# Expert 0's rows by one-hot products, a store waited for one stage later, and the last value pages split over two engines

## What was changed

Three things. In stage two SyncE issues the last four pages of slot 2 on a semaphore of their own, and GpSimd only those of slot 3. The store of the samples' states signals a semaphore that outlives the stage, the stage no longer waits for it, and stage three waits for it ahead of the one load that overwrites the stored buffer, which is moved behind the loads of expert 1's up weights. In stage four the rows of expert 0 come from `h2r` in SBUF by six matmuls with the one-hot columns and a copy by ScalarE; there is no gather for turn 0, the bias products of turn 0 stand behind the down biases, and five working buffers lie in `h2r`.

```diff
--- before.py
+++ after.py
@@ -98,6 +98,7 @@
 
 def build(nc, i, o, ctx, stop):
     S = Sems(nc)
+    states_out = nc.alloc_semaphore("states_out")
 
     def sb(name, shape, dt=F32, c=ctx):
         return c.enter_context(nc.sbuf_tensor(name, shape, dt))
@@ -829,13 +830,13 @@
             nc.scalar.activation(t_[:, 0:416], bk[:, 0:416], ACT.Copy)
             nc.scalar.activation(t_[0:16, 416:432], bk[0:16, 416:432], ACT.Copy).then_inc(S["fcopy"], 1)
 
-        def value_pages(eng, b2, s):
+        def value_pages(eng, b2, s, landed=None):
 
             for j in range(4):
                 page = eng.value_load(pts[0:1, bass.ds(b2 * 16 + (s * 4 + j), 1)], min_val=0,
                                       max_val=i["cache_v"].shape[1] - 1)
                 eng.dma_start(kc[:, s, j], cv[bass.ds(page, 1)].rearrange("o t x -> t (o x)")).then_inc(
-                    S[f"vslot{s}_in"], 16)
+                    S[landed or f"vslot{s}_in"], 16)
 
         @block.sync
         def _(sp):
@@ -851,13 +852,15 @@
                 for s in (0, 1):
                     sp.wait_ge(S[f"vslot{s}_used"], b2)
                     value_pages(sp, b2, s)
+            sp.wait_ge(S["vslot2_used"], 3)
+            value_pages(sp, 3, 2, "vslot2_last")
             sp.wait_ge(S["scan_S"], 3)
             sp.dma_start(o["delta_prompt"][0, 0].rearrange("h k v -> k h v"), St[:, :, :]).then_inc(S["stored2"], 16)
             sp.wait_ge(S["sS_done"], 8)
 
             sp.wait_ge(S["vslot3_in"], NS // 2 * 64)
-            sp.dma_start(o["delta_sample"][0].rearrange("b h k v -> k (b h) v"), sS).then_inc(S["stored2"], 16)
-            sp.wait_ge(S["stored2"], 32)
+            sp.dma_start(o["delta_sample"][0].rearrange("b h k v -> k (b h) v"), sS).then_inc(states_out, 16)
+            sp.wait_ge(S["stored2"], 16)
 
             sp.wait_ge(S["pa_in"], 16)
 
@@ -899,9 +902,8 @@
                         b2 = 1 if h == 4 else 2
                         pool.wait_ge(S[f"vslot{s}_used"], b2)
                         value_pages(pool, b2, s)
-            for s in (2, 3):
-                pool.wait_ge(S[f"vslot{s}_used"], 3)
-                value_pages(pool, 3, s)
+            pool.wait_ge(S["vslot3_used"], 3)
+            value_pages(pool, 3, 3)
 
         @block.scalar
         def _(act):
@@ -1097,7 +1099,10 @@
                 for n in range(NPAGE):
                     slot = 2 * (b % 2) + n // 4
                     if n % 4 == 0:
-                        pe.wait_ge(S[f"vslot{slot}_in"], (b // 2 + 1) * 64)
+                        if (b, slot) == (7, 2):
+                            pe.wait_ge(S["vslot2_last"], 64)
+                        else:
+                            pe.wait_ge(S[f"vslot{slot}_in"], (b // 2 + 1) * 64)
                     a = n % 4
                     last = mm(bank[VB][32 * a:32 * a + 32, :], stage[b % 2][:, 32 * n:32 * n + 32], kc[:, slot, n % 4],
                               start=b % 4 == 0 and n < 4, stop=b % 4 == 3 and n >= 4)
@@ -1507,9 +1512,11 @@
             sp.dma_start(wr[:, :, :], i["w_router"][0].rearrange("(k p) n -> p k n", p=P)).then_inc(S["wr_in"], 16)
             sp.dma_start(brt[:, :], i["b_router"].to_broadcast([P, NEXP])).then_inc(S["wr_in"], 16)
 
-            for j, e in ((1, 0), (4, 1)):
-                for h in range(2):
-                    load_half(sp, j, e, h)
+            load_half(sp, 1, 0, 0)
+            for h in range(2):
+                load_half(sp, 4, 1, h)
+            sp.wait_ge(states_out, 16)
+            load_half(sp, 1, 0, 1)
             sp.wait_ge(S["mixed"], 2 * KT)
             for h in range(2):
                 load_half(sp, 0, 0, h)
@@ -1720,19 +1727,18 @@
     lcol = sb("lcol", [P, 2], c=blk4)
     rowf = sb("rowf", [P, T], c=blk4)
     comb = sb("comb", [P, T], c=blk4)
-    xg = sb("xg", [P, 512], c=blk4)
     xT = sb("xT", [P, 4, P], c=blk4)
-    g1 = sb("g1", [P, 512], c=blk4)
     sig = sb("sig", [P, 512], c=blk4)
-    u1 = sb("u1", [P, 512], c=blk4)
-    hT2 = sb("hT2", [P, 4, P], c=blk4)
-    ysb = sb("ysb", [P, 512], c=blk4)
     bgu = sb("bgu", [2 * NEXP, D], c=blk4)
     pick = sb("pick", [2 * NEXP, NEXP], c=blk4)
     sel = sb("sel", [2 * NEXP, SLOTS], c=blk4)
     hi64 = sb("hi64", [P, 1], c=blk4)
     bdn = sb("bdn", [NEXP, D], c=blk4)
     weT = sb("weT", [NEXP, T], c=blk4)
+
+    late = [h2r[:, t // 2, 512 * (t % 2):512 * (t % 2) + 512] for t in range(5)]
+    xg, g1, u1, ysb = late[:4]
+    hT2 = late[4].rearrange("p (a b) -> p a b", a=4)
     rowi = sig[:, :].bitcast(I32)[:, 0:T]
     LATE = [(4, 5), (2, 6), (3, 7)]
 
@@ -1790,14 +1796,12 @@
                     bounds_check=2 * T - 1, oob_is_err=False).then_inc(S["xg_in"], 16)
 
             pool.wait_ge(S["h2_stored"], 48)
-            pool.wait_ge(S["xg_zero"], 1)
             nc.gpsimd.iota(rowi, [[2, T]], -NOROW, 0).then_inc(S["rowi"], 1)
-            gather(0)
             n = turns(pool)
             with pool.Fori(0, n) as turn:
                 pool.wait_ge(S["xgT_full"], turn + 1)
                 gather(turn + 1)
-            pool.wait_ge(S["xg_in"], n * 16 + 16)
+            pool.wait_ge(S["xg_in"], n * 16)
 
         @block.tensor
         def _(pe):
@@ -1848,26 +1852,43 @@
                               start=True, stop=True)
                 return last
 
+            def first_rows():
+
+                pe.wait_ge(S["oh"], 1)
+                for t in range(3):
+                    n = COUNT[t]
+                    for a in range(2):
+                        last = mm(bank[2][64 * a:64 * a + 64, :], oh[0:n, t, a], h2r[0:n, t, 512 * a:512 * a + 512],
+                                  start=t == 0, stop=t == 2)
+                last.then_inc(S["first_rows"], 1)
+
+            first_rows()
             lists(0, 0)
             for t in range(3):
                 n = COUNT[t]
-                last = tr(bank[6][0:NEXP, P * t:P * t + n], dest[0:n, t, :, 1], ident[0:n, 0:n])
+                last = tr(bank[3][0:NEXP, P * t:P * t + n], dest[0:n, t, :, 1], ident[0:n, 0:n])
             last.then_inc(S["weT_full"], 1)
-            pe.wait_ge(S["bgu_in"], 32)
-            biases(0)
-
             def expert(turn, j, before, rows=combine):
 
-                pe.wait_ge(S["xg_in"], (turn + 1) * 16)
+                if rows is down_biases:
+                    pe.wait_ge(S["first_in"], 1)
+                else:
+                    pe.wait_ge(S["xg_in"], turn * 16)
                 for t in range(4):
                     last = tr(bank[6][:, P * t:P * t + P], xg[:, :].rearrange("p (c t) -> p t c", t=4)[:, t], ident[:, :])
                 last.then_inc(S["xgT_full"], 1)
                 lists(turn + 1, (turn + 1) % NEXP)
+                if rows is down_biases:
+                    pe.wait_ge(S["weT"], 1)
+                    pe.wait_ge(S["bdn_in"], 16)
                 if rows is combine:
                     pe.wait_ge(S["down_evac"], turn)
                     pe.wait_ge(S["comb_set"], turn)
                     pe.wait_ge(S["added2"], turn)
                 rows(0, (4, 5)).then_inc(S["comb0"], 1)
+                if rows is down_biases:
+                    pe.wait_ge(S["bgu_in"], 32)
+                    biases(0)
                 pe.wait_ge(S["xT"], turn + 1)
                 product("gate", 0, xT, j, before)
                 pe.wait_ge(S["added0"], turn + 1)
@@ -1885,8 +1906,6 @@
                 product("down", 3, hT2, j + 2, before)
 
             n = turns(pe)
-            pe.wait_ge(S["weT"], 1)
-            pe.wait_ge(S["bdn_in"], 16)
             expert(0, 0, 0, down_biases)
             expert(1, 3, 0)
             with pe.Fori(0, rounds(pe)) as five:
@@ -1902,6 +1921,8 @@
         @block.scalar
         def _(act):
             nc.scalar.preload_act_table(ACT.Sigmoid)
+            act.wait_ge(S["first_rows"], 1)
+            nc.scalar.activation(xg, ps(2, P, 512), ACT.Copy).then_inc(S["first_in"], 1)
             with act.Fori(0, turns(act)) as turn:
                 act.wait_ge(S["gate_evac"], turn + 1)
                 nc.scalar.activation(sig[:, :], g1[:, :], ACT.Sigmoid, scale=1.702).then_inc(S["sig"], 1)
@@ -1927,7 +1948,6 @@
 
             def tokens(k):
                 dve.wait_ge(S["idx_full"], k + 1)
-                dve.wait_ge(S["xg_in"], k * 16)
                 tt(idx[:, :], bank[7][:, 0:1], hi64[:, :], ALU.add).then_inc(S["idx"], 1)
 
             def columns():
@@ -1947,7 +1967,6 @@
                 cp(sel[:, :], pick[:, bass.ds(e, 1)].to_broadcast([2 * NEXP, SLOTS])).then_inc(S["sel"], 1)
 
             onehot(0, 0)
-            nc.vector.memset(xg[:, :], 0.0).then_inc(S["xg_zero"], 1)
             nc.vector.memset(hi64[0:64, :], float(NOROW)).then_inc(S["hi64"], 1)
             nc.vector.memset(hi64[64:P, :], float(NOROW + 1)).then_inc(S["hi64"], 1)
             for n in range(2):
@@ -1960,7 +1979,7 @@
             dve.wait_ge(S["rowi"], 1)
             cp(rowf[:, :], rowi).then_inc(S["rowf"], 1)
             dve.wait_ge(S["weT_full"], 1)
```

(4 more changed lines are left out.)

## What the kernel has to compute

```python
def _layer(x, ...):
    h = _rmsnorm(x, g_mix)
    ... = _split_cols(jnp.einsum('btd,de->bte', h, w_in))
    ...                                   # causal conv, gated delta rule -> o_a, S_new
    ...                                   # forgetting attention over k_all, v_all -> o_f
    mixed = jax.nn.sigmoid(gate_a) * (o_a @ p_a) + jax.nn.sigmoid(gate_f) * (o_f @ p_f)
    x = x + mixed @ w_o
    y = _moe(_rmsnorm(x, g_ffn).reshape(B * T, D_MODEL), w_router, ...)
    x = x + y.reshape(B, T, D_MODEL)

# samples attend to 8 pages of 128 past tokens each
k_past = cache_k[l][page_table].reshape(Bd, -1, H_F, HD_F)
v_past = cache_v[l][page_table].reshape(Bd, -1, H_F, HD_F)

# _moe: top 4 of 32 experts, D_MODEL = D_EXP = 1024
def expert(args):
    xi, e = args
    gate = jnp.minimum(xi @ w_gate[e] + b_gate[e], SWIGLU_LIMIT)
    up = jnp.clip(xi @ w_up[e] + b_up[e], -SWIGLU_LIMIT, SWIGLU_LIMIT)
    return ((up + 1.0) * gate * jax.nn.sigmoid(SWIGLU_ALPHA * gate)) @ w_down[e] + b_down[e]
```

## Baseline

| | before |
|---|---|
| time, median of 3 | 1438.82 us (1435.9 to 1439.2) |
| profiled execution, own time | 1436.86 us |
| its span, granted TensorE clock | 1435.2 us, 0.961 |
| busy: PE, PEld, DVE, ACT, POOL | 1329.9, 628.7, 541.4, 178.6, 89.2 us |
| moved by DMA | 484.68 MB, mean 338 GB/s |
| GB/s in slices of 35.9 us, from 502 us on | 298, then 425 to 428 to the last but one |
| last instruction of stage two (DVE) | ends at 401.7 us |
| store of the samples' states, issue to landing | 9.4 us |

### Profiler output for the unedited kernel

How to read it: one execution, slowest core, us unless ns; L and a number is a source line. 1 busy time by engine, 2 the same in 40 slices (tenths; PEclk the granted TensorE clock), 3 DMA queues, 4 the chain that set the end, 5 groups by cost and what they waited for, 6 DMA issues and landing times.

```text
span 1435.2 us, 17337 instructions
## 1 busy us (share of the span) xinstructions
PE 1329.9 (93%) x6540; PEld 628.7 (44%) x6540; DVE 541.4 (38%) x1149; ACT 178.6 (12%) x403; POOL 89.2 (6%) x129
## 2 busy tenths in 40 slices
PE   7999998978889699999999999999999899998997
PEld 6775888964365433333333333333333233332332
DVE  3523976737521522323333332233223232232323
ACT  2334113115300100000000000000000000000000
POOL 0000003402200000000000000000000000000000
PEclk9999997997879689999999999999999999999999
DMA  7523983013798579999999999999999999999996
GB/s 229 208 80 106 360 274 135 31 44 120 243 330 345 207 298 426 425 426 427 426 427 428 427 427 427 426 428 427 428 426 428 427 428 427 427 427 428 427 428 250
DMA packets 72928, 484.68 MB, mean 338 GB/s; under 512 B 12045, under 2 KB 16661, under 8 KB 48176
## 3 DMA queue, kind: packets, MB, share of 16 engines
q1 hardware_dynamic: 57252, 449.72, 76.0%
q10 hardware_dynamic: 10356, 21.17, 4.2%
q0 software_dynamic: 5280, 13.25, 2.8%
HBM read 482.35 MB, written 5.92 MB: 340 GB/s over the span
## 4 chain that ended last, share of the span: by engine, by line
PE 37%; DMA 26%; DVE 3%; issue 0%; ACT 0%; DVEq 0%; POOLq 0%; ACTq 0%
PE bank L1831 30%; DMA wgx<-in_w_up 6%; DMA wux<-in_w_up 6%; DMA wd<-in_w_up 6%; DMA wg<-in_w_up 3%; DMA wu<-in_w_up 3%; PE bank L1841 2%; PE bank L1821 2%; PE bank L1881 1%; DVE u L1986 1%; DVE u L1983 1%; PE bank L1812 1%; PE bank L1863 1%; PE bank L1847 1%; DMA xg<-h_dram,idx 0%
## 5 line engine op out<-in xcount | busy, mean ns | idle before, releaser
L504 PE MATMUL bank<-hT,wg 128*128 128x280 f32 x640 | 156.7, 405 | 1.1 <-DVE hT L633 1.1
L1942 DVE TENSOR_TENSOR xr<-xr,bank 128x512 f32<-128x512 f32 (+1 forms) x198 | 126.2, 678 | 30.9 <-PE bank L1841 27.3
L504 PEld LDWEIGHTS bank<-hT,wg 128*128 128x128 f32 x640 | 122.5, 193 | 31.4 <-DVE hT L633 1.2
L1969 DVE COPY xT<-bank 128x512 f32<-128x512 f32 x32 | 22.1, 691 | 224.7 <-PE bank L1863 224.7
L1841 PE MATMUL bank<-ysb,comb 64*128 64x512 f32 (+1 forms) x384 | 105.3, 626 | 0.8 <-ACT ysb L1912 0.8
L1831 PE MATMUL bank<-wg,xT 128*64 128x512 f32 x416 | 94.7, 607 | 5.6 <-DMA wg<-in_w_up 5.6
L1831 PE MATMUL bank<-wgx,xT 128*64 128x512 f32 x416 | 92.8, 596 | 5.5 <-DMA wgx<-in_w_up 5.5
L1831 PE MATMUL bank<-wu,xT 128*64 128x512 f32 x416 | 92.8, 596 | 5.1 <-DMA wu<-in_w_up 5.1
L1831 PE MATMUL bank<-wux,xT 128*64 128x512 f32 x416 | 92.8, 596 | 4.8 <-DMA wux<-in_w_up 4.6
L1983 DVE TENSOR_SCALAR u<-bank 128x512 f32<-128x512 f32 x32 | 22.1, 691 | 185.4 <-PE bank L1831 185.4
L1976 DVE TENSOR_SCALAR g<-bank 128x512 f32<-128x512 f32 x32 | 22.1, 691 | 185.4 <-PE bank L1831 185.4
(11 more groups left out here) (433 smaller groups left out, 1568.6 us busy)
## 6 DMA issues: line engine op xcount, KB each, us to landing
wu<-in_w_up SPq DMA_DIRECT2D x14, 2048.0 KB, 37.2
wux<-in_w_up SPq DMA_DIRECT2D x14, 2048.0 KB, 40.4
wg<-in_w_gate SPq DMA_DIRECT2D x14, 2048.0 KB, 38.2
wgx<-in_w_gate SPq DMA_DIRECT2D x14, 2048.0 KB, 40.2
wd<-in_w_down SPq DMA_DIRECT2D x14, 2048.0 KB, 38.6
wg<-in_w_down SPq DMA_DIRECT2D x14, 2048.0 KB, 40.9
wu<-in_w_gate SPq DMA_DIRECT2D x12, 2048.0 KB, 36.7
wd<-in_w_up SPq DMA_DIRECT2D x12, 2048.0 KB, 37.4
```

The source lines that it names most:

```text
L504: last = mm(ps(b, P, T), w[:, k, P * c:P * c + P], hT[:, k], start=k == 0, stop=k == 7)
L1942: last = tt(xr[0:n, t, c], xr[0:n, t, c], bank[banks[a]][0:n, :], ALU.add)
L1969: cp(xT[:, :, :], ps(6, P, 4, P)).then_inc(S["xT"], 1)
```

## A guess before measuring

The expert weight stream was taken to set the end, restarting when the first gate product frees its buffer, so all ahead of it counts. Gains of 5.3 + 4.5 = 9.8 us gave 1429 us, range 1425 to 1434.

## On the chip

About level: a run takes 0.36% less time than it did.

| | before | after |
|---|---|---|
| time, median of 20 runs each, taken together | 1439.66 us (1435.9 to 1449.7) | 1436.95 us (1428.8 to 1440.9) |
| ratio of the times | | 0.9964, 95% interval 0.9948 to 0.998 |
| profiled execution: span, granted clock | 1435.2 us, 0.961 | 1435.3 us, 0.960 |

The change makes the kernel 0.36% faster, about 5.2 us (2.9 to 7.5), where 9.8 were forecast; 1436.95 us lies above the forecast 1429 and its range of 1425 to 1434. The two profiled executions have the same span all the same: the one of before took 1436.86 us, 2.8 us under its median.

A forecast was written before the change was run, and what follows sets the result against it.

The forecast's parts named there:

- 5.3 from stage two: End of stage two: with pages issued by two engines and no store wait, stage three starts near 399.5 us, not 404.77.
- 4.5 from the start of stage four: Start of stage four: one-hot matmuls replace expert 0's gather and the clock rises sooner, together put at 4.5 us gained.
- the pages would be there before TensorE asked: End of stage two: with SyncE issuing slot 2's pages, slot 3's should be there at about 389.5 us.
- the arithmetic would end 4.7 us sooner: End of stage two: the arithmetic, last at 401.7 us, should end near 397.
- the store would no longer hold the stage: End of stage two: the 2 MB store held it open until about 402.8 us; without it stage three starts near 399.5.
- the wait of 2.99: End of stage two: TensorE waits 2.99 us because GpSimd issues the last eight value pages 1.15 us apart.
- the clock at the start of stage four: TensorE busy from 490 us, not 500, speeds the clock: gate product 7.02 instead of 8.96 us, part of down biases 1.9 instead of 3.6.
- the 0.7 us left of the gather: Start of stage four: rows' transposes start about 2.7 us earlier, bias products take 2.0 back, 0.7 us remains.
- The end follows the first gate product: Stage four: the end moves with the moment the first expert's gate product frees its buffer and the weight stream restarts.
- The reordered half load: Load of the second half of expert 0's up weights: claimed to have tens of microseconds of slack.
- The strongest way to the other side: Start of stage three: store holds up SyncE's queue, weights land late, both gains lost plus 3 us, 1442 us; slower 0.03.

## Looking back

### Why the forecast had the direction right and the size wrong

**The main cause of the measured gain is the shorter end of stage two.** Forecast were 1429 us (1425 to 1434), 9.8 us less than before: 5.3 from stage two and 4.5 from the start of stage four. Measured were 1436.95 us. The kernel became 0.36% faster, some 5.2 us (2.9 to 7.5). With the changes of stages two and three alone, expert 0's rows still gathered, it was 0.39% faster (0.18 to 0.61%). With the one-hot rows alone the ratio was 0.9988 with 1.0 inside its interval. In the traces the stretch from the end of the sixth sample's value products to the first matmul of stage three fell from 22.4 to 16.9 us, 5.5 us. Stage three came out 2.4 us shorter too, over instructions that the change leaves alone but for the order of loads; that is taken up under what stays open. With the changes of stages two and three alone it stayed at 85.0 us, as before, and the gain was there all the same.

**The forecast for stage two, 5.3 us, was met with 5.5, in part by luck.** It held that the pages would be there before TensorE asked, that the arithmetic would end 4.7 us sooner, and that the store would no longer hold the stage. The only term that it named for the 4.7 us was the wait of 2.99. TensorE still waited after the change, 1.24 and 0.89 us for the two slots, against 2.99 before: the last page landed 4.8 us behind its issue (395.45 to 400.29 us) instead of 3.1 (390.27 to 393.38). Beside it SyncE's last pages, and the store of the prompt's state issued behind them at 393.49 us, were in flight. The 5.5 us are made up so: the last value products start 9.5 us after the sixth sample's instead of 11.0 (1.5 us); from there to the last VectorE instruction it takes 5.3 us instead of 8.4 (3.0 us, the same instructions at full instead of half clock for most of them); and the next stage starts 2.1 us after that instead of 3.0 (1.0 us). The middle term is the largest, and the forecast had no reason for it. In the kernels in which TensorE waited over 3 us for the last pages (one-hot rows alone 3.27 us, store alone 3.17) this tail took 7.8 us, in the four in which the wait right before it was 0.66 to 0.89 us it took 5.3 us, and with the pages moved alone, behind a wait of 1.47 us, 6.9 us, with the clock at half from about 396.1 to 399.5 us. That the shorter wait is what keeps the clock up is argued from these profiles, one for each kernel; no run changed the wait alone.

That two issuing engines bring less than they seem to is what the Trainium skill says ("Trainium Kernel Development and Optimization", Quick Reference, Key Constraints): DMAs issued from several engines share the same 16 DMA engines, and only issue time is saved. The trace agrees: counted from the end of the sixth sample's value products, the last page was issued 4.7 us later instead of 7.9, and TensorE got it 9.5 us later instead of 11.0. Of 3.2 us of issue time saved, 1.5 arrived.

**The two parts of stage two had to come together.** The store alone left the stretch at 21.4 us and the pages alone at 20.9, both at 16.9, from 22.4 before. With the store moved alone, the arithmetic still ended late; with the pages moved alone, the arithmetic ended 4.2 us before the next stage could start, since that waited for the store, which took 9.1 us to land. In the traces, gains of 1.0 and 1.5 us by themselves became 5.5. The times alone do not resolve this: the ratios were 0.9985 and 0.9976, and both intervals hold 0.9965.

**The step that failed is the clock at the start of stage four: 3.6 us of the 4.5 put on that part, and worth next to nothing.** The forecast said that TensorE, busy from 490 us instead of 500, would get its full clock sooner, and that the first gate product would take 7.02 instead of 8.96 us and part of the down biases 1.9 instead of 3.6. These savings and the 0.7 us left of the gather add up to 4.3, not 4.5. Measured, the gate product took 8.82 us and the down biases 3.62 as before. In the changed kernel TensorE was busy 19 of the 20 us from 490 to 510, and the granted clock stood at 0.50 all that time; it rose inside the gate product, as it had before the change. With the gain from the clock gone, the rest of that part is a change of hands on the chain. From the end of the first one-hot to the transposes of the rows, 9.6 us (gather 6.79 us, lists and issue before it) became 7.7 us (one-hot products 5.58, lists 1.46, transposes of the expert weights 0.70): 1.9 us gained. Behind them, the bias products that the gather had hidden took 1.9 us back, and the next list products 0.4 us more. The forecast had put this at 0.7 us of gain; from the first one-hot to the end of the gate product it measured a loss of 0.3 us (25.1 to 25.4 us).

The Trainium skill ("TensorE: Matmul & The Clock Gate", Part 1, What's actually happening) says that the default state of TensorE is the throttled one and that activity releases it. By that rule TensorE's early start should have brought the clock early and with it most of the forecast's 4.5 us. The trace does not bear this out for the work done here: products of 64 stationary columns, narrow list products, transposes, products over 32 partitions and the first part of the gate product kept TensorE busy for 19.5 us before the clock rose. Here the measurement decides.

**That the clock is what is missing was shown by giving it.** With seven more full-size matmuls on TensorE in the time that it waited for the router's arithmetic, their results unused, the changed kernel took 0.9924 of the time before (0.9901 to 0.9948, six executions) instead of 0.9964, and the stretch was 20.5 us instead of 25.4; the one-hot products ran in 2.87 us instead of 5.58. The same seven matmuls beside the gather, with the changes of stages two and three, brought it from 26.9 to 25.4 us. So in the traces one-hot rows are worth about 4.9 us when the clock is up, and little that can be told from chance when it is not: 25.1 and 25.4 us against 24.6 to 26.9 in the four kernels with a gather and no filler. In the times the comparison at full clock is 3 us and not resolved.

**What held.** The end follows the first gate product: in eight profiles 919.6 to 920.5 us lie between its end and the end of the span. The reordered half load cost nothing that shows. The strongest way to the other side, a store that holds up the weights of stage three, was not seen: in the window from 430 to 460 us the DMA moved 427 GB/s after and 418 before, and the first 64 products of stage three took 17.2 us after and 18.3 before.

**What stays open.** Stage three was shorter in every profile with one-hot rows: 82.5 and 82.6 us against 85.0 in each of the four with a gather, and with the filler 82.1 against 83.9. Its instructions are the same but for the filler. With a gather the clock fell to half within the second group of logits products (32 columns), in the changed kernel hardly before their end. The group with the changes of stages two and three alone, and then in the changed kernel:

```profile
476.80 3.02 PE L1582 MATMUL bank<-wr,co 128*128 128x32 f32 x16 [0.36 <-DVE co L1650]
...
476.33 1.97 PE L1582 MATMUL bank<-wr,co 128*128 128x32 f32 x16 [0.36 <-DVE co L1650]
```

Whether that is chance in when the clock falls, or hangs on the one-hot rows, eight profiles do not tell. If it hangs on them, 2.4 us of the change's gain in the trace are theirs; the time of the one-hot rows alone (1.7 us faster, from 4.5 faster to 1.0 slower) neither shows nor excludes it. Nor was it tried to keep the bias products ahead of the one-hot products, and what in the work before the gate product left the clock low is open too.

### What to carry to other kernels

When a wait on the critical path is replaced by TensorE work, price that work at the clock that the trace shows for that moment, and do not book a clock gain from TensorE's being busy earlier; look also at whether the clock falls around a wait ahead of the stretch, as it did around the 3 us wait for the last pages. Where a stage ends on a join of two late things, here the arithmetic behind the last pages and a store, take both away or expect little. And compare stretches between two events of the same trace rather than whole profiles: two spans that agree to 0.1 us hid a 5.5 us gain behind 8.4 us of clock in untouched code.

### What the runs showed of the hardware

- A busy TensorE did not get its clock back for 19.5 us: work from 490.98 us on, clock 0.50 until about 510.4 us. At the start of stage three, on products of 128 stationary columns over 128 partitions, whose first starts at 407.67 us, the window from 410 to 420 us already shows 0.93.
- It fell with TensorE busy but for 0.43 us: with the filler it was 1.00 from 484 to 490 us, with TensorE busy 5.57 of the 6 us, and 0.51 from 492 to 498 us, behind narrow list products and transposes.
- The same tail of stage two took 5.3 us behind a wait of less than 1 us, 6.9 us behind one of 1.47 us and 7.8 us behind one of over 3 us; behind one of 2.99 us it took 8.4.
- The gather of 128 half rows took from 6.79 us (before) to 7.86 us (with the changes of stages two and three alone).
